# The order of the weight rows in HBM: chunk by chunk, or partition by partition

**Trace summary.** One profiled execution on the slowest core, in us unless ns is written; L12 is line 12 of the kernel. 1 busy time (PEld: TensorE's weight loads), 2 busy tenths in 40 slices (PEclk: granted clock), 3 DMA queues, 4 the chain that ended last, 5 costly groups with the idle time before them and its releaser, 6 DMA issues.

```text
span 394.6 us, 5503 instructions; the slowest of 8 cores (393.5 to 394.6 us)
## 1 busy us (share of the span) xinstructions
PE 296.9 (75%) x1832; PEld 109.7 (28%) x1834; DVE 145.3 (37%) x270; ACT 119.4 (30%) x242; POOL 103.9 (26%) x101
## 2 busy tenths in 40 slices
PE   0699675888579677577547357889998999999674
PEld 0233222336123111033005121223233543452132
DVE  0600814500100020306125779999997500011001
ACT  2021101010500021111001165998878365420001
POOL 1000000024000000000575228880646553325300
PEclk9999998899755586856555556999899979998999
DMA  7999999999999999999999999999999999999993
GB/s 196 323 357 342 339 334 342 349 350 319 332 340 325 349 355 342 341 341 331 320 341 345 338 329 345 342 336 337 327 337 331 328 344 339 339 322 345 336 327 120
DMA packets 18927, 129.60 MB, mean 328 GB/s; under 512 B 2600, under 2 KB 2984, under 8 KB 3368
## 3 DMA queue, kind: packets, MB, share of 16 engines
q1 hardware_dynamic: 9074, 65.22, 48.9%
q0 software_dynamic: 9392, 63.26, 47.3%
q10 hardware_dynamic: 434, 0.76, 0.6%
HBM read 132.83 MB, written 0.26 MB: 337 GB/s over the span
## 4 chain that ended last, share of the span: by engine, by line
DMA 33%; PE 23%; SPq 23%; DVE 8%; issue 7%; ACT 4%; POOL 1%; POOLq 0%; DVEq 0%; ACTq 0%
DMA ring<-in_weights 27%; SPq L338 21%; PE ps L814 7%; DMA ring<-in_up,index 6%; PE ps L879 5%; DVE ring L1140 5%; PE ps L796 4%; ACT same L550 3%; SPq L342 2%; PE ps L593 1%; PE ps L858 1%; PE ps L825 1%; PE ps L667 1%; PE ps L799 1%; PE ps L849 1%
## 5 line engine op out<-in xcount | busy, mean ns | idle before, releaser
L550 ACT ACTIVATE same<-ps,small 128x1024 f32<-128x1024 f32 (+7 forms) x80 | 76.5, 961 | 33.7 <-PE ps L796 24.6
L418 POOL DMA_INDIRECT ring<-in_down,index x32 | 49.7, 1554 | 120.4 <-PE ps L593 94.2
L1140 DVE SCALAR_TENSOR_TENSOR ring<-ring,xrep 128x2048 f32<-128x2048 f32 x32 | 71.9, 2287 | 14.9 <-DMA ring<-in_down,index 14.9
L593 PE MATMUL ps<-ring,hg 128*64 128x512 f32 x192 | 50.1, 653 | 26.7 <-DVE fold_rep L956 13.8
L814 PE MATMUL ps<-same,spread 128*32 128x512 f32 (+3 forms) x288 | 54.4, 607 | 3.9 <-DVE spread L1149 3.5
L414 POOL DMA_INDIRECT ring<-in_up,index_up x31 | 41.4, 1335 | 54.5 <-DVE index_up L1184 24.3
L593 PE MATMUL ps<-ring,xg 128*32 128x512 f32 x128 | 28.1, 951 | 22.0 <-DMA ring<-in_weights 22.0
L796 PE MATMUL ps<-code 32*128 32x512 bf16 (+3 forms) x144 | 33.8, 400 | 8.6 <-ACT same L550 8.1
L879 PE MATMUL ps<-ring,spread 128*32 128x512 f32 x216 | 33.8, 638 | 3.2 <-DMA ring<-in_up,index_up 3.2
L593 PE MATMUL ps<-ring,mix 128*32 128x512 f32 x128 | 23.8, 830 | 8.5 <-DMA ring<-in_weights 8.5
L593 PEld LDWEIGHTS ps<-ring,hg 128*64 128x64 f32 x192 | 14.5, 148 | 55.6 <-issue 55.5
(11 more groups left out here) (198 smaller groups left out, 288.2 us busy)
## 6 DMA issues: line engine op xcount, KB each, us to landing
ring<-in_weights SPq DMA_DIRECT2D x60, 1024.0 KB, 33.4
pool_w<-in_pool_w SPq DMA_DIRECT2D x1, 1024.0 KB, 36.6
keys<-in_keys SPq DMA_DIRECT2D x1, 1024.0 KB, 33.4
hT<-in_hT ACTq DMA_DIRECT2D x1, 512.0 KB, 4.3
ring<-in_down,index POOLq DMA_INDIRECT x32, 30.3
ring<-in_up,index_up POOLq DMA_INDIRECT x31, 21.4
out<-out_sb SPq DMA_DIRECT2D x1, 192.0 KB, 2.1
vec<-in_vec ACTq DMA_DIRECT2D x1, 160.0 KB, 9.8
```

The source lines that it names most:

```text
L418: nc.gpsimd.indirect_dma_start(rows[:, :], None, down_d, bass.IndirectOffsetOnAxis(ap=index[:, i:i + 1], axis=0)).then_inc(s_rows[load % R ...
L550: nc.scalar.activation(same[n % len(same)][:, lo - h * SPLIT:hi - h * SPLIT], seen.rearrange("p a c -> p (a c)")[:, lo - h * SPLIT:hi - h ...
L593: m = matmul(ps[part:part + width, bank, :], stationary[:, k0 + k, :], ring[c % RING][:, k * COLS:(k + 1) * COLS], start=(r == 0 and k * w ...
L1140: v_.scalar_tensor_tensor(out=rows, in0=rows, scalar=1.0, in1=xrep[:], op0=ALU.mult, op1=ALU.mult, accum_out=hidden[:, i:i + 1]).then_inc( ...
```

**Starting point.**

| what | before |
|---|---|
| median of 3 runs | 397.3 us (397.27 to 397.67) |
| the profiled execution's own time | 396.2 us |
| its span, slowest core (fastest) | 394.6 us (393.5) |
| TensorE busy | 296.9 us, 75% |
| VectorE, ScalarE, GpSimd busy | 145.3, 119.4, 103.9 us |
| DMA, mean over the span | 328 GB/s, 129.60 MB in 18927 packets |
| of the chain of waits: DMA, TensorE, SyncE's queue | 33%, 23%, 23% |
| a weight load, issue to landing (median) | 33.4 us |

**Computes.**

```python
hn = rms_norm(h, mix_norm_g[l])
proj = hn @ w_in[l]                                  # 2048 x 3072
...
ya = jnp.einsum("btgc,gcd->btgd", pooled, pool_w[l]).reshape(B, T, POOL_WIDTH) * pool_scale[l]
...
yb = cv @ conv_pw_w[l] + conv_pw_b[l]                # 1024 x 1024
h = h + jnp.concatenate([ya, yb], axis=-1) @ w_out[l]      # 2048 x 2048
h = h + peer_ffn(rms_norm(h, ffn_norm_g[l]), peer_wq[l], peer_keys[l], peer_down[l], peer_up[l])
...
# in peer_ffn: 8 heads x 16 experts for each token, chosen by top-k
q = (xn @ wq)                                        # 2048 x 2048
u = jnp.take(down, ib, axis=0)
...
v = jnp.take(up, ib, axis=0)
```

**Modification.** The host now stores the weights as [128 partitions, 60 chunks, 2048], so that one partition's rows of all chunks follow each other (480 KB), and the permutation of a chunk's rows is gone. The DMA of chunk n reads from each partition's 480 KB the n-th 8 KB. Sizes, slots, order and waits are as they were.

```diff
@@ block.sync
         for load in range(CHUNKS):
             if load >= RING:
                 wait_freed(sp, load - RING)
-            rows = weights_d[load].rearrange("(d a) n -> a d n", d=4)
-            sp.dma_start(ring[load % RING][:, :], rows).then_inc(s_ring[load % RING], 16)
+            sp.dma_start(ring[load % RING][:, :], weights_d[:, load, :]).then_inc(s_ring[load % RING], 16)
@@ kernel, on the host
     weights = np.stack([matrices[w][0][matrices[w][1] * group + r] for w, group, r in ORDER])
     assert weights.shape[0] == CHUNKS

-    weights = weights.reshape(CHUNKS, P // 4, 4, CHUNK).transpose(0, 2, 1, 3).reshape(CHUNKS, P, CHUNK)
+    weights = weights.transpose(1, 0, 2)
```

**Predicted.** The prediction took transfers to bound the kernel through the first half, the weights' queue filling 193 us. Nothing removed and perhaps 0.1 x 2.9 us added gave 397.3 + 0.3 = 397.6 us, range 395.7 to 401.5.

**Effect.** The edit hardly moved the run time (+0.38%).

The changed kernel takes 398.52 us in the median (398.21 to 399.28, 7 runs) against 397.27 us of the kernel before on the same chip (7 runs). The ratio is 1.0038, with a 95% interval of 1.0028 to 1.0048: slower by 1.25 us between the medians and by 1.5 us by the ratio, a small loss that is clear of the noise. Executions in which the cores of one die ran slower, like one of the kernel before at 406.9 us, are left out of all ratios and mean spans.

What follows compares the result with a forecast made beforehand.

Steps and rivals of the forecast that it cites:

- The sum: Whole kernel: nothing removed, perhaps 0.1 x 2.9 us added in the weight loads, 397.3 + 0.3 = 397.6 us.
- Nothing removed or added: Weights' queue: the change removes no byte or packet, 8 KB rows, 128 to a chunk, same order and ring.
- Engines at their own pace explain most of the rate: Weight loads against gathers: 340 against 335 GB/s, 1.5% apart, so locality in HBM explains at most a little.
- locality term: Weight loads: cost of distance in HBM, perhaps 0.1 x 2.9 us added, where 2.9 us is 1.5% of 193 us.
- The order in which the rows are read: Weight loads: simpler access pattern's issue hardly counts; permuted loads take 2.48 us in the median, waiting for queue room.
- The way to slower: Weight loads: regular, wide stride drops them at least to the gathers' rate, 2.9 us, 400.2 us or more; slower 0.35.
- The way to faster: Weight loads: neighbouring rows disturb each other, spreading lifts the rate half a per cent or more, some 396.3 us; faster 0.22.

**Why the prediction was right or wrong.**

The prediction gave 397.6 us, from 395.7 to 401.5, with no measurable change as the likeliest case (0.43) and slower next (0.35). The kernel took 398.52 us and is slower by 0.38% (0.28% to 0.48%). The time lies in the range, and the side with the second largest chance came about. The sum leaned to slower too, but by 0.3 us. The range reached up to 401.5 us for a regular stride whose rows meet in the memory, and that had no visible share; that the measured time lies inside owes something to luck.

**The cause.** The weights come from HBM a little slower, because the 128 rows of a chunk, 8 KB each, no longer touch each other. Read from the eight cores of the profiled executions, the weight stretch from 20 to 200 us moved 340.5 GB/s before and 337.5 GB/s after, while the gathers from 220 to 380 us stayed at 335.9 and 336.3 GB/s. That is 0.9% of the 193 us that the weights' queue fills, 1.7 us, against 1.6 us in the mean span of the eight cores in the same two executions, 1.4 us in that of all executions, and 1.25 us between the medians (1.5 us by the ratio). With each row alone and 24, 480, 484 or 1032 KB to the next the kernel took between 1.0030 and 1.0041 of the time before; with the chunks in four runs of 256 KB, 15.25 MB apart, it took 1.0017, and in the mean span 0.1 us more than before, where the layouts with rows alone took 0.8 us (24 KB apart) to 1.5 us more. So it is not that a chunk is spread over 60 MB, but that its rows are parted.

**Nothing removed or added: right.** Packets, bytes and the queue's 48.9% of the span are unchanged, and the cheaper issue (385 ns at the least, 578 ns before) bought nothing, as the median issue stayed at 2.5 us.

**"Engines at their own pace explain most of the rate": this step failed.** A DMA share of 1.00 says only that each engine always has a packet open. The trace's record of every 8 KB packet on the weights' queue gives, as means over the cores, and beside it the share of 20 to 200 us in which an engine had any packet open (one profiled execution of each kernel):

```
                      median ns   mean ns   share open
before                309         385.2     0.998
the change            309         387.5     0.993
480 KB, permuted      309         387.4     0.994
484 KB apart          309         387.4     0.992
1032 KB, permuted     309         387.9     0.996
1 MB, plain order     309         387.0     0.999
24 KB apart           309         385.6     0.994
runs of 256 KB        309         385.2     0.998
15 MB apart           309         388.9     0.991
512 KB apart          309         453.4     0.983
```

At 309 ns for each packet, 16 engines would move 16 x 8192 / 309 = 424 GB/s; they moved 340. The engines spent a fifth of their busy time beyond this pace, and the median never moves.

The layouts changed two things: the tail of slow packets, and the time in which an engine has no packet open, which the share of 1.00 rounds away. From 20 to 200 us alone the mean 8 KB packet went from 383.1 to 384.5 ns (0.4%) and the share from 0.998 to 0.993 (0.5%), together the 0.9% of the rate. At 24 KB nearly all of the loss is time between packets; with the chunk in one piece in plain order all of it is longer packets. Kernels that differ only in the addresses read differ in both, so what changed is on the memory's side; what makes the fifth that every layout has, the kernel before too, is not shown.

The Trainium skill (HBM Reference, Specifications) states about 358 GB/s for each core when both cores of a pair stream and about 425 GB/s for a core alone. The 340.5 GB/s of the trace lies 5% under the first, and the 424 GB/s of the median packet agrees with the second. No run here had a core alone.

**The size of the locality term: too small.** The prediction took the gathers, 335 against 340 GB/s, for the cost of rows that lie anywhere, 2.9 us, and counted a tenth of it, 0.3 us. The measured 1.25 to 1.5 us is about half of it. The discount rested on the point before: an engine at its own pace would not have felt the memory. Nor were the gathers a clean price: over the eight cores of the kernel before their mean 8 KB packet took 384.7 ns from 220 to 380 us, against 383.1 ns in the weight stretch, which is 0.4% of the 1.3% between 335.9 and 340.5 GB/s. The rest is time without an open packet (share 0.991 against 0.998) and the gathers' greater number of tiny packets.

**The order in which the rows are read: put at nothing.** The prediction priced the simpler access pattern by its issue alone. With each chunk still in one piece of 1 MB but in plain order, the kernel took 1.0017 of the time before (1.0005 to 1.0029), 0.6 us more in the mean span. With the rows 480 KB apart the order no longer mattered: 1.0036 permuted, 1.0038 plain.

**The way to slower, "a regular, wide stride meets in the same parts of the memory": real, but not what happened here.** With partitions 512 KB apart instead of 480 KB the kernel took 446.4 to 451.4 us in five executions and the weight stretch moved 280.8 GB/s; with four blocks 15 MB apart it took 403.3 us, and 397.6 us once 256 KB of unused space broke the coincidence. At 480 KB neither 4 KB of padding (1.0041) changed anything nor a distance of 1032 KB in permuted order, which gives each row the low 20 address bits that it had before (1.0035), so that mechanism has no share that can be seen. The Trainium skill (DMA: Bandwidth & Descriptors, Latency and other measured facts, HBM row pitch at large powers of two) gives, for copies from HBM to HBM, 207 GB/s at a pitch of 512 KB and 103 at 4 MB, and the full 214 again when 4 KB are added to the 4 MB. That a wide power of two costs rate agrees, but at 512 KB the loss here was 18%; the padding was tried here only at 480 KB, where there was no collapse to cure.

**The way to faster: did not occur.** No layout that parted neighbouring rows was faster than the one in a piece.

**What stays open.** Why the order matters for a chunk in one piece is not shown. By the Trainium skill (DMA: Bandwidth & Descriptors, The descriptor swizzle) engines 0 to 7 write partitions 0 to 3, 4 to 7, and so on to 28 to 31, with four more each. If each engine begins with its lowest partition, the rows read first lie side by side in the permuted order, and with 24 KB between them in plain order. That neighbours help when they are read at the same time fits this and the 1.0030 with the rows 24 KB apart, but no run shows which engine reads which row when, and it is argued, not shown. Nor is it known what in the memory the neighbours share.

**What to carry to other kernels.**

Where HBM feeds the kernel, keep what one DMA loads in one piece or in long runs (four runs of 256 KB, set well apart, cost 0.1 us in the mean of the cores), and let rows that are fetched together be neighbours; here that was worth 0.3% to 0.4% of the time, and a tidy layout by partition gave it away. Before using a layout with a fixed pitch, look at the pitch: 512 KB in place of 480 KB cost 48 us or more, and blocks 15 MB apart cost 6 us, both with not a byte more to read. A DMA share of 1.00 doesn't say who sets the pace; compare the median packet with the mean one, and read the share to three digits.

**What the runs showed of the hardware that was not expected.**

The simple access pattern let SyncE issue its first loads faster (385 ns in place of 578 ns), and with it the activations, which ScalarE's queue issues at the start, landed later: hT after 8.9 us in place of 4.3 us, and TensorE's first matmul of the input projection began at 16.5 us in place of 13.8 us. On every core of the four kernels with the simple pattern hT took 7.8 to 9.6 us, on every core of the six with the permuted one 3.5 to 5.6 us. The changed kernel's slowest core (landing, and the first of the 192 matmuls):

```profile
DMA to landing us min/median/max: 8.9/8.9/8.9
...
L592 PE MATMUL ps<-ring,hg x192: 592/592/1112, 16.5 to 87.5; 128*64 128x512 f32 x192
```

It costs nothing in the end. The kernel by partition with the permutation kept has the early start, as the same rows of its slowest core show, and is as slow as the changed one (1.0036 against 1.0038):

```profile
DMA to landing us min/median/max: 3.7/3.7/3.7
...
L592 PE MATMUL ps<-ring,hg x192: 592/592/1116, 13.6 to 87.2; 128*64 128x512 f32 x192
```

Here the wait at the start was free: the queue behind it stayed full (a DMA share of 0.99 or 1.00 from 20 us on), and TensorE began the last of these matmuls at 87.5 us on the slowest core of the changed kernel, against 87.0 us in the kernel before.
